# Two of eight channel chunks of a 31-tap causal convolution: from diagonal matmuls on TensorE to tap-by-tap steps on GpSimd

### What is the reference?

```python
a, g = jnp.split(conv_in, 2, axis=-1)                  # 1024 channels each
u = a * jax.nn.sigmoid(g)
u = causal_depthwise_conv(u, conv_w[l], conv_b[l])     # 31 taps, one filter per channel
u = jax.nn.silu(layernorm(u, conv_ln_g[l], conv_ln_b[l]))
q = (rmsnorm(q_lat, q_norm[l]) @ w_uq[l])              # 8 heads, 128 + 64
kv = (rmsnorm(kv_lat, kv_norm[l]) @ w_ukv[l])          # k_nope and v of 8 heads
...
attn = causal_attention(q_full, k_full, v)
mix = jnp.concatenate([rmsnorm(u, conv_out_norm[l]),
                       rmsnorm(attn, attn_out_norm[l])], axis=-1) @ w_out[l]
```

### What does the change do?

The two chunks (6 and 7) are computed on GpSimd. The first tap is one instruction with the bias; each of the other 30 taps is a multiplication into a scratch tile and an addition to the output, for each chunk, with a wait of GpSimd on its own semaphore before each pair. The diagonal weights on ACT, the matmuls on PE and the eviction with the bias on DVE go. In GpSimd's queue the convolution stands ahead of `column_pool` for `kv`.

```diff
-        diag = tx[:].rearrange("p c t -> p (c t)").rearrange("p (n k) -> p n k", k=P)
-        diag_done, conv_pe = sem("diag_done"), sem("conv_pe")
-
-        def diag_act(act):
...
-        def long_conv_pe(pe):
...
+        tap2, prod2 = sem("tap2"), sem("prod2")
+
+        def conv_pool(pool):
+
+            pool.wait_ge(cols_loaded, 16)
+            pool.wait_ge(u_done, 2)
+            tmp = lambda c: ar[:, 56 + c - CV, :]
             for c in range(CV, CC):
+                nc.gpsimd.tensor_scalar(ar[:, Z1 + c, :], ar[:, U1 + c, :], col("conv_w", c * CONV_K + CONV_K - 1),
+                                        col("conv_b", c), ALU.mult, ALU.add).then_inc(tap2, 1)
+            for s in range(1, CONV_K):
+                for c in range(CV, CC):
+
+                    pool.wait_ge(tap2, (CC - CV) * s)
+                    w = col("conv_w", c * CONV_K + CONV_K - 1 - s)
+                    nc.gpsimd.tensor_scalar(tmp(c)[:, s:T], ar[:, U1 + c, 0:T - s], w, None, ALU.mult).then_inc(prod2, 1)
+                for c in range(CV, CC):
+                    y = ar[:, Z1 + c, s:T]
+                    pool.wait_ge(prod2, (CC - CV) * s)
+                    nc.gpsimd.tensor_tensor(y, y, tmp(c)[:, s:T], ALU.add).then_inc(tap2, 1)
@@ conv_norms_dve
-            dve.wait_ge(conv_pe, 1)
-            for c in range(CV, CC):
-                nc.vector.tensor_scalar(ar[:, Z1 + c, :], ps[:, c - CV, 0:T], col("conv_b", c), None, ALU.add)\
-                    .then_inc(tap1, 1)
-            dve.wait_ge(tap1, CV * CONV_K + CC - CV)
+            dve.wait_ge(tap1, CV * CONV_K)
+            dve.wait_ge(tap2, (CC - CV) * CONV_K)
@@ gpsimd's queue
             pool.dma_start(rope_m[:], A["rope_m"]).then_inc(aux_loaded, 16)
+            conv_pool(pool)
             column_pool(pool, 0, rs_kv, "kv")
             rel_pool(pool)
@@ ScalarE's queue
             ahead_("w_out")
-            diag_act(act)
             attention_act(act, ATTN["latent"], conv_norms_act(act))
@@ TensorE's queue
             rope_pe(pe)
-            long_conv_pe(pe)
             attention_pe(pe, ATTN["latent"], ...
```

More of the change, by code:

```diff
@@ L1022, in build @@
         CV = CC - 2
-        diag = tx[:].rearrange("p c t -> p (c t)").rearrange("p (n k) -> p n k", k=P)
-        diag_done, conv_pe = sem("diag_done"), sem("conv_pe")
-        def diag_act(act):
-            act.wait_ge(products, AHEAD_P + G["w_out"].p0)
-            act.wait_ge(aux_loaded, 16 * N_AUX)
-            for c in range(CV, CC):
-                for s in range(CONV_K):
-                    nc.scalar.activation(diag[:, (c - CV) * CONV_K + s, :], ident[:], ACT.Copy,
-                                         scale=col("conv_w", c * CONV_K + CONV_K - 1 - s)).then_inc(diag_done, 1)
-        def long_conv_pe(pe):
-            pe.wait_ge(u_done, 2)
-            for c in range(CV, CC):
[L1038 to L1043, removed]
+        tap2, prod2 = sem("tap2"), sem("prod2")
[3 more added lines that the diff above has]
+            tmp = lambda c: ar[:, 56 + c - CV, :]
+            for c in range(CV, CC):
+                nc.gpsimd.tensor_scalar(ar[:, Z1 + c, :], ar[:, U1 + c, :], col("conv_w", c * CONV_K + CONV_K - 1),
[9 more added lines that the diff above has]
+                    nc.gpsimd.tensor_tensor(y, y, tmp(c)[:, s:T], ALU.add).then_inc(tap2, 1)
         class Attention:
```

### What does the profiler show before the change?

How to read it: one execution, slowest core, us unless ns; L and a number is a source line. 1 busy time by engine, 2 the same in 40 slices (tenths; PEclk the granted TensorE clock), 3 DMA queues, 4 the chain that set the end, 5 groups by cost and what they waited for, 6 DMA issues and landing times.

```text
span 2791.7 us, 36829 instructions
## 1 busy us (share of the span) xinstructions
PE 2568.7 (92%) x14276; PEld 2207.2 (79%) x14276; DVE 1707.9 (61%) x2240; ACT 1289.4 (46%) x1628; POOL 19.3 (1%) x40
## 2 busy tenths in 40 slices
PE   6989697999999999979999768898799999999997
PEld 5868376888888888868878548787688888888886
DVE  5889566665655644465685435457676676665454
ACT  4445455544444443454444432446554444544342
POOL 0000000000000000000010000000000000000000
PEclk9999698999999999989999868999999999999998
DMA  6543043565555555535565300154356555555553
GB/s 204 173 134 121 0 150 122 182 193 183 194 182 194 183 194 180 182 122 195 183 209 183 112 1 1 50 191 153 114 160 194 184 192 184 192 187 190 175 193 115
DMA packets 235787, 436.15 MB, mean 156 GB/s; under 512 B 14233, under 2 KB 32681, under 8 KB 235553
## 3 DMA queue, kind: packets, MB, share of 16 engines
q1 hardware_dynamic: 232368, 424.02, 46.9%
q0 software_dynamic: 2160, 6.44, 0.7%
q10 hardware_dynamic: 1152, 4.19, 0.4%
HBM read 432.51 MB, written 3.69 MB: 156 GB/s over the span
## 4 chain that ended last, share of the span: by engine, by line
PE 85%; DVE 9%; ACT 3%; issue 2%; DMA 1%; DVEq 0%; SPq 0%; ACTq 0%
PE ps L719 49%; PE ps L722 24%; DVE w_lo L425 2%; PE ps L1254 1%; PE ps L1041 1%; PE ps L877 1%; DVE ar L1017 1%; PE ps L1234 1%; PE ps L710 1%; PE ps L711 1%; PE ps L708 1%; PE ps L1613 1%; DVE x L823 1%; PE ps L1610 1%; PE ps L1604 1%
## 5 line engine op out<-in xcount | busy, mean ns | idle before, releaser
L719 PE MATMUL ps<-x,w_hi 128*128 128x512 f32 x4840 | 1543.5, 400 | 84.6 <-DVE x L823 58.8
L425 DVE TENSOR_TENSOR w_lo<-w_raw,w_hi 128x1024 fp32r<-128x1024 f32 (+3 forms) x820 | 986.0, 1208 | 775.5 <-ACT w_hi L419 773.3
L419 ACT ACTIVATE w_hi<-w_raw 128x1024 fp32r<-128x1024 f32 (+3 forms) x820 | 853.9, 1047 | 1020.9 <-PE ps L722 949.5
L722 PEld LDWEIGHTS ps<-x,w_lo 128*128 128x128 f32 x4840 | 920.5, 190 | 218.2
L722 PE MATMUL ps<-x,w_lo 128*128 128x256 f32 x4840 | 961.5, 280 | 0.0
L719 PEld LDWEIGHTS ps<-x,w_hi 128*128 128x128 f32 x4840 | 748.3, 191 | 94.2 <-issue 73.1
L719 PE MATMUL ps<-h,w_hi 128*128 128x512 f32 x1408 | 443.7, 397 | 4.5 <-DVE w_lo L425 4.5
L722 PEld LDWEIGHTS ps<-h,w_lo 128*128 128x128 f32 x1408 | 265.3, 188 | 62.9
L722 PE MATMUL ps<-h,w_lo 128*128 128x256 f32 x1408 | 277.2, 278 | 0.0
L719 PEld LDWEIGHTS ps<-h,w_hi 128*128 128x128 f32 x1408 | 214.8, 189 | 5.1 <-DVE w_lo L425 5.1
L461 ACT ACTIVATE half<-ps 128x512 f32<-128x512 f32 x182 | 107.2, 594 | 113.5 <-PE ps L722 113.5
(11 more groups left out here) (262 smaller groups left out, 1467.5 us busy)
## 6 DMA issues: line engine op xcount, KB each, us to landing
w_raw<-in_w_gate SPq DMA_DIRECT2D x88, 1024.0 KB, 5.2
w_raw<-in_w_up SPq DMA_DIRECT2D x88, 1024.0 KB, 5.1
w_raw<-in_w_down SPq DMA_DIRECT2D x88, 1024.0 KB, 5.1
w_raw<-in_w_in SPq DMA_DIRECT2D x80, 1024.0 KB, 5.1
w_raw<-in_w_out SPq DMA_DIRECT2D x32, 1024.0 KB, 5.1
w_raw<-in_w_xkv SPq DMA_DIRECT2D x8, 1024.0 KB, 5.1
w_raw<-in_w_uq SPq DMA_DIRECT2D x18, 256.0 KB, 3.8
w_raw<-in_w_ukv SPq DMA_DIRECT2D x16, 256.0 KB, 4.0
```

Of the source, the lines that this page charges most:

```text
L419: nc.scalar.activation(w_hi[:, u % HIS, 0:ks.stop - ks.start, cs], w_raw[:, slot(g, j), ks, cs], ACT.Copy)\
L425: nc.vector.tensor_tensor(w_lo[:, slot(g, j), ks, cs], w_raw[:, slot(g, j), ks, cs], w_hi[:, u % HIS, 0:ks.stop - ks.start, cs].bitcast(F3 ...
L719: nc.tensor.matmul(bank, w_h(k, cs), x(k).rearrange("p a n -> p (a n)"), start=(n == 0 and k == 0), stop=False)
L722: ins = nc.tensor.matmul(bank[:, T:2 * T], w_l(k, cs), x(k)[:, 0, :], start=False, stop=(final and k == ks.stop - 1))
```

### What were the times without the change?

| what | value |
|---|---|
| time, median of 3 runs | 2794.22 us (2792.91 to 2795.26) |
| time of the profiled execution | 2793.81 us |
| its span | 2791.7 us |
| mean granted TensorE clock | 0.954 |
| PE busy | 2568.7 us (92%) |
| DVE busy | 1707.9 us (61%) |
| ACT busy | 1289.4 us (46%) |
| POOL busy | 19.3 us (1%), 40 instructions |
| PE's diagonal matmuls, L1041, in the chain of waits | 25.21 us from 257.05 us on |
| ACT's diagonal weights, L1032, from 190 to 345 us | 18.2 us in 62 instructions |

### What was predicted before the run?

DVE was taken to set the pace, waiting at V's eviction for the kv column behind GpSimd's 78 us convolution: 54.5 us later, less 3 us, about 52 us, so 2846 us, range 2822 to 2885 us.

### Did it help?

| what | before | after |
|---|---|---|
| median of 4 runs | 2794.74 us (2792.91 to 2796.13) | 2883.09 us (2881.34 to 2884.05) |
| span of the profiled execution | 2791.7 us | 2881.3 us |
| mean granted TensorE clock | 0.954 | 0.933 |
| DVE busy | 1707.9 us | 1710.8 us |
| POOL busy | 19.3 us | 126.7 us |

The account below looks back on a forecast made before the run.

Parts of the forecast that it names:

- DVE sets the pace, and PE's matmuls lie beside it: Before the attention: DVE's last 48 tap steps run until 282.7 us, with PE's 25.21 us of diagonal matmuls beside them.
- the 3 us that were to come back: Without PE's diagonal matmuls, DVE's 1.47 us idle time before the first scores and the two chunks' eviction return, some 3 us.
- The column behind the convolution: In GpSimd's queue the kv column waits for all 122 instructions; V is evicted near 302.5 us, 54.5 us later.
- The price of GpSimd: 62 multiplications at 0.3 us, 60 additions at 0.5 us, 60 waits at 0.1 us; taken as 78 us, ending at 298 us.
- bounds of 55 and 110 us: GpSimd's convolution: the summed prices as lower bound; double as upper, since DVE's two-input work until 248 us may hold GpSimd back.
- the slope of a memset: From GpSimd's memsets: about 0.83 ns a column and 0.1 us fixed; an addition with two inputs at twice the slope.
- The estimate of 2830 us: Estimated kernel total if an addition costs about 0.6 us, by the skill's 4497 ns for 2048 columns.
- The sum: V's eviction 54.5 us later, less 3 us returned, so about 52 us slower: 2846 us.
- The other side: If GpSimd's 122 instructions took under 23 us, the column would come in time, kernel about 2791 us; faster 0.02.

### Why was the prediction right in its mechanism and short in one term?

**The main cause** is the time that GpSimd needs for two chunks of the convolution: 112.7 us, from 220.93 to 333.6 us, where PE had needed 25.21 us beside DVE's own tap steps. The path of DVE waits for it. As the change was made, DVE waits at the eviction of V, since the kv column is issued behind the convolution: 87.18 us of idle time. With the column issued first the kernel still took 2851.27 us, 57 us over the one before, and DVE waited 41.08 us for the convolution itself. By the measured times the length of the convolution costs 57 us, and its place ahead of the column another 32 us. By the traces the shares are nearer to 49 and 40 us: GpSimd's second column request, far behind the change, came at 1253.74 us before, at 1302.80 us with the column first and at 1342.87 us as changed, and the other 8 us of the column-first run were lost behind it, in stages that no edit touches and for a cause that stays open.

**DVE sets the pace, and PE's matmuls lie beside it: right, but the 3 us that were to come back did not.** The prediction expected about 3 us back from their removal. With the two chunks' convolution left out on every engine, the layer norm's first reduction came 2.7 us earlier, but the kernel took 2793.12 us, a ratio of 0.9994 (0.9985 to 1.0004). The chain of waits had named PE's matmuls with 25.21 us; they were on it because two nearly equal paths ran side by side: DVE's tap steps ended at 282.72 us, and the diagonal matmuls with the first scores behind them at 284.19 us, 1.47 us later. The 2.7 us were given back later, when the attention's matmuls ran at a lower granted clock (0.67 in place of 0.83 in the 20 us behind that reduction), which the prediction did not see.

**The column behind the convolution: right.** The prediction had DVE stand at the eviction of V until all 122 instructions were over, and 4.5 us for the column's way; the trace has 4.4 us (333.6 to 337.97 us). With one chunk in place of two on GpSimd the convolution ended 46.8 us earlier, and so did that wait.

**The price of GpSimd: the term that was mis-sized.** The prediction took 78 us for the convolution, between bounds of 55 and 110 us; it took 112.7 us, over the upper bound. The step that failed took the slope of a memset for that of a multiplication, 0.3 us each; measured with DVE standing it is 888 ns. An addition, put at 0.5 us, is 685 ns. With these means, 62 of the one (55.1 us), 60 of the other (41.1 us) and 5.5 us of waits give 101.7 us; the other 11 us were lost beside DVE before 252 us, where a multiplication took 1731 ns and an addition 1048 ns. A memset reads nothing, and it was no bound for an instruction that reads a tensor and multiplies. The factor's column in SBUF was not the reason: with a constant in its place the multiplication still took 811 ns. Why the multiplication with one tensor input costs more than the addition with two stays open.

The Trainium skill (GPSIMD Engine Reference, Performance versus the Vector engine) has an addition of 2048 columns at 4497 ns, an estimated 2.2 ns a column. The trace agrees: with DVE standing an addition of 250 columns took 710 ns and one of 226 took 660 ns, 2.1 ns a column. The estimate of 2830 us that the prediction set beside its own was low mainly since it took the multiplication by the memset's slope.

**The sum.** Predicted were 52 us (2846 us), measured 88 us (2883.09 us), at the upper edge of the stated 2822 to 2885 us. That it fell inside is luck: by the prediction's own terms its upper bound of 110 us for the convolution gives some 2878 us, and only the margin beyond that held the measured time. The convolution's end, 333.6 us for the predicted 298 us, is 35.6 us of that gap of 37 us. The other side, that GpSimd's 122 instructions take under 23 us and the column comes in time, was far off, as the prediction had it.

### What carries over to other kernels?

Before work moves to an idle engine, price each of its instructions from a row of the same instruction on that engine; where there is none, one short run of that instruction alone is worth more than a slope taken from a memset. Then follow the queue that the work is put into: whatever stands behind it in program order, a small DMA too, inherits its end, and moving that DMA ahead moves what is left of the wait to the next reader: here 32 of 88 us came back. And the time that the chain of waits gives to the work that is taken away is no gain by itself: look at how long the other engine's path beside it still runs.

### What did the runs show of the hardware?

GpSimd and DVE slow each other, and not evenly. Beside DVE's mixed work up to 252 us (the splits of the weights into `w_hi` and `w_lo`, products and tap steps) a multiplication on GpSimd took 1731 ns in place of 888 ns. With the column issued first the traces part the two: while DVE ran three weight splits in a row, two multiplications took 4.30 us together, and the splits took 3.67 us in place of 3.49 us; beside tap steps alone a multiplication took 960 ns (897 ns in the same stretch of the changed kernel, with DVE standing), while DVE's 48 tap steps took 28.82 us in place of 21.03 us. So in these stretches the splits held up GpSimd, and the tap steps were themselves held up. The Trainium skill (GPSIMD Engine Reference, Specifications) has the two engines share their SBUF interfaces, with contention when a DVE instruction reads two SBUF inputs. The trace agrees as far as it goes: the splits and tap steps beside which GpSimd slowed have two inputs in SBUF each; no run here took the second input away.

The granted clock can take back what an edit won. With the two chunks' convolution left out on every engine the granted clock in the 20 us behind the first reduction was 0.67, between the levels 0.5 (1.2 GHz) and 1.0 (2.4 GHz), where the kernel before had 0.83. That stretch up to the first scaling of the layer norm took 30.5 us (286.50 to 317.00 us) in place of 26.4 us (289.16 to 315.60 us), though DVE's work in it is the same. It is tempting to put this down to the diagonal matmuls, which kept PE busy for 25 us just before the attention. The runs do not show that: the changed kernel lacks them too, PE stood during its tap steps as well, and its stretch took 27.9 us (377.94 to 405.87 us) with 0.79 in the first 20 us. Why the clock fell a second time in the one run, near 301 us, and not in the other stays open.
